# A decoder layer on eight cores: another order for the first group's projections and for the end of the last half

## The chip, the cores and the metric

The kernel runs on one Trainium2 chip, on 8 cores, one batch element each, with no traffic between cores. The metric is the device time of the slowest core in microseconds (us): before the change the median of 3 runs is 978.28 us (977.96 to 978.54).

## What is computed

`x` is 2048 tokens by 1024 per core. One layer, in this order:

```
h   = RMSNorm(x);  [q|k|v|q_r|f_r|i_r|g_r] = h @ W_in
A   = sliding-window attention (8 query heads, 2 key heads, window 128, sinks,
      rotary embedding on 16 of 64 dims)
R   = gated linear recurrence (4 heads of 128, chunks of 64, a state carried on)
x  += concat(RMSNorm(A), RMSNorm_head(R) * silu(g_r)) @ W_out
x  += CrossAttn(RMSNorm(x), RMSNorm(mem))      (4 heads, 256 memory tokens)
x  += SwiGLU(RMSNorm(x));  y = RMSNorm_final(x)
```

## The kernel before, in words

Activations are held transposed (features on partitions, tokens on columns) in four groups of 512 tokens, `X[0..3]`. A weight unit is 128 x 1024 (eight 128 x 128 blocks), so a projection of a group is 8 matmuls of 512 columns (L457; L470 with the operands changed over, 32 of 128 columns, for values), which accumulate in one of eight PSUM banks.

Every engine's instructions are written out by hand, in one function per engine (`pe_program`, `act_program`, `dve_program`, `pool_program`, `sp_program`). An engine takes its instructions strictly in order; semaphores join them, and the class `Buf` keeps for each buffer who filled it last and who gave it back. Dense results go round PSUM banks 0, 1, 2 (`Plan.dense`), so the fourth result waits until the first has been read. PE is TensorE, ACT ScalarE, DVE VectorE, POOL GpSimd (which issues the weight loads), SP SyncE (which issues the loads of x, positions and small tiles).

The first stage is eight halves (`half(hi)`), two per group of tokens. A half has fixed work (recurrence of heads a, b; the rest of the recurrence of the half before, heads c, d; attention of two blocks n0, n1) and ten slots with filler work. Ahead of half 0 the first group needs its own norm (`square`, `sums`, `norm_root`, `scaled`), the rotary tables (`tables`, `sin_tables`) and the projections listed in `QKV`: keys `k`, values `v`, `qr` (the 128 query columns that are rotated), and `q0` to `q3`. A rotation needs the projection, its copy with halves changed over by a matmul (`swap`, L499), cosine and sine, three DVE operations (`rope`, L1408 to L1416), and then SP writes the rotated rows into `KA` and `QA` (`rope_rows`), of which the scores (L705) are made.

In half 7 the filler is `xa` (keys of the cross attention folded with its query weights, L562) and `wout(2, 0..3)` (output projection of group 2, L511). There DVE also scales group 0 for the cross attention (`half_norm(7)`, into `H1`, L1334). Behind half 7, up to the loop over `NIT` items, stands a hand-written passage called the tail here: `hg("g", 14)`, `wout(2, 4..7)`, the recurrence of heads 14 and 15 (`hg_T`, `hg_U`, `hg_A`, `hg_O`; on DVE `hg_rec`, eight chained state steps each, L1457), the norm of the last attention output (`att_sum`, `att_root`, `att_scale`), the first cross scores (`x_scores(0)`, L815) and `xb(0..3)` (values folded with the output weights, L583). Then comes the loop of cross attention, and the SwiGLU.

## Time and profile before

| | |
|---|---|
| median of 3 runs | 978.28 us |
| the profiled execution | 977.35 us |
| its span, first to last instruction, slowest core (5) | 976.3 us |
| spans of the 8 cores | 973.7 to 976.3 us |
| mean granted TensorE clock of the cores | 0.987 to 0.990 |
| TensorE busy | 925.9 us, 95% |
| VectorE, ScalarE, GpSimd busy | 51%, 43%, 16% |

The span is that of one profiled execution on its slowest core; the profiled execution's time has 1.05 us around it. Stretches are given in us from the span's start. In the timeline a row is: start, length, engine, line, operation, output and inputs, count, and in brackets how long the engine had been idle and what ended that.

### The profile page before, as it was taken

Reading aid. Unit: us, or ns where it says so; the run is one execution under the profiler, and the core shown is the slowest. Engines: PE = TensorE matmul, PEld = TensorE weight load, DVE = VectorE, ACT = ScalarE, POOL = GpSimd, SP = SyncE. Lnnn points to the kernel's source line nnn. Section 1 sums busy time; section 2 is a strip of 40 time slices with the busy share of each in tenths; the row PEclk is TensorE's granted clock in tenths of the full one; section 3 lists DMA queues with packets and bytes.
Section 4 is the critical chain, followed back from the end, with each engine's and each line's share of the span. In section 5 each row is a group of like instructions: output and inputs, shape, how many; then the busy total and the mean of one; then the engine's idle time right before and its main releaser. Section 6 shows DMA issues by size and latency. Waiting matters only on the chain.

```text
span 976.3 us, 17099 instructions; the slowest of 8 cores (973.7 to 976.3 us)
## 1 busy us (share of the span) xinstructions
PE 925.9 (95%) x5205; PEld 450.3 (46%) x5205; DVE 500.6 (51%) x909; ACT 423.0 (43%) x739; POOL 153.4 (16%) x311
## 2 busy tenths in 40 slices
PE   4888999999999789999999999999999999999996
PEld 1444475456456344444444444444444444444444
DVE  4268678597585766677683222332111342112377
ACT  3488877977878646555542111000111001111343
POOL 5113343223223241100020000100000000000000
PEclk9989999999999999999999999999999999999999
DMA  9994398653561774300237212221223221000036
GB/s 179 171 231 104 63 133 251 100 88 99 115 88 38 148 120 76 54 1 1 44 54 119 40 28 42 41 38 29 34 44 44 41 38 20 2 0 1 1 117 228
DMA packets 41557, 74.87 MB, mean 77 GB/s; under 512 B 3968, under 2 KB 9856, under 8 KB 41344
## 3 DMA queue, kind: packets, MB, share of 16 engines
q0 software_dynamic: 25488, 45.82, 31.3%
q1 hardware_dynamic: 15984, 27.96, 8.7%
q8 instruction: 48, 0.79, 0.3%
q14 instruction: 37, 0.30, 0.1%
HBM read 109.48 MB, written 9.44 MB: 122 GB/s over the span
## 4 chain that ended last, share of the span: by engine, by line
PE 86%; DVE 5%; issue 3%; ACT 2%; DMA 2%; SPq 0%; DVEq 0%; ACTq 0%; POOL 0%; POOLq 0%
PE PS L933 31%; PE PS L511 16%; PE PS L457 12%; PE PS L815 6%; PE PS L601 5%; PE PS L903 4%; PE PS L470 3%; PE PS L705 1%; PE PS L544 1%; DVE X L1773 1%; PE PS L723 1%; DMA T<-pos 1%; DVE H L1334 1%; PE PS L731 1%; PE PS L425 1%
## 5 line engine op out<-in xcount | busy, mean ns | idle before, releaser
L933 PE MATMUL PS<-HTF,W 128*128 128x512 bf16 x1408 | 304.9, 379 | 0.7 <-DVE HTF L1334 0.7
L933 PEld LDWEIGHTS PS<-HTF,W 128*128 128x128 bf16 x1408 | 137.7, 98 | 167.2 <-issue 1.4
L1299 ACT ACTIVATE GS<-PS 128x512 f32<-128x512 f32 x88 | 52.5, 597 | 345.2 <-PE PS L933 345.2
L1794 POOL DMA_DIRECT2D W<-wu x174 | 92.9, 550 | 556.8 <-PE PS L933 186.6
L1744 DVE TENSOR_TENSOR HID<-PS,GS 128x512 bf16<-128x512 f32 x88 | 60.9, 692 | 230.3 <-PE PS L933 229.2
L457 PE MATMUL PS<-H,W 128*128 128x512 bf16 x576 | 141.5, 389 | 10.1 <-DVE H L1334 5.9
L511 PE MATMUL PS<-HID,W 128*128 128x512 bf16 x480 | 103.9, 379 | 0.0
L1421 DVE TENSOR_TENSOR X<-PS,X 128x512 f32<-128x512 f32 x96 | 66.0, 691 | 72.2 <-PE PS L511 59.2
L457 PEld LDWEIGHTS PS<-H,W 128*128 128x128 bf16 x576 | 54.2, 99 | 76.2 <-issue 23.5
L511 PEld LDWEIGHTS PS<-HID,W 128*128 128x128 bf16 x480 | 47.0, 98 | 56.6
L1803 POOL TENSOR_SCALAR SGB<-ST,LG 128x128 bf16<-128x128 f32 x112 | 46.3, 414 | 102.3 <-DVE ST L1457 91.6
L601 PE MATMUL PS<-XO,W 128*128 128x512 bf16 x256 | 59.8, 379 | 0.6 <-DVE XO L1670 0.6
L815 PE MATMUL PS<-H,W 128*128 128x512 bf16 x256 | 58.2, 379 | 1.2 <-DVE H L1334 1.2
L903 PE MATMUL PS<-HID,W 128*128 128x512 bf16 (+1 forms) x280 | 50.3, 336 | 0.7 <-DVE X L1764 0.6
L1334 DVE SCALAR_TENSOR_TENSOR H<-X,PRM,NR 128x512 bf16<-128x512 f32 x64 | 44.6, 746 | 2.6 <-ACT NR L966 2.3
L470 PE MATMUL PS<-W,H 128*128 128x128 bf16 x640 | 41.9, 229 | 0.2 <-DVE X L1430 0.2
L470 PEld LDWEIGHTS PS<-W,H 128*128 128x128 bf16 x640 | 40.0, 104 | 3.2 <-issue 2.1
L815 PEld LDWEIGHTS PS<-H,W 128*128 128x128 bf16 x256 | 25.0, 98 | 31.9 <-issue 2.3
L601 PEld LDWEIGHTS PS<-XO,W 128*128 128x128 bf16 x256 | 24.9, 98 | 30.0 <-issue 2.1
L903 PEld LDWEIGHTS PS<-HID,W 128*128 128x128 bf16 x280 | 27.0, 98 | 23.0 <-issue 1.3
L1457 DVE SCALAR_TENSOR_TENSOR ST<-ST,LG,PS 128x128 f32<-128x128 f32 x96 | 33.1, 345 | 8.1 <-POOL SGB L1803 3.1
L1311 ACT ACTIVATE FQ<-X 128x512 bf16<-128x512 f32 (+1 forms) x40 | 21.2, 542 | 33.4 <-DVE X L1764 27.1
(144 smaller groups left out, 1044.9 us busy)
## 6 DMA issues: line engine op xcount, KB each, us to landing
W<-wu POOLq DMA_DIRECT2D x158, 256.0 KB, 5.2
X<-xT SPq DMA_DIRECT2D x12, 1024.0 KB, 10.9
yT<-X SPq DMA_DIRECT2D x6, 1024.0 KB, 4.3
W<-wu POOLq DMA_DIRECT2D x16, 224.0 KB, 3.3
X<-xT SPq DMA_DIRECT2D x8, 256.0 KB, 7.3
yT<-X SPq DMA_DIRECT2D x8, 256.0 KB, 2.2
T<-pos SPq DMA_DIRECT2D x4, 256.0 KB, 7.1
MEMX<-memT SPq DMA_DIRECT2D x1, 1024.0 KB, 31.4
```

Of the source, the lines that this page charges most:

```text
L457: mm = pe.matmul(M.PS[pb][:, :], lhsT=w[:, c * 128:(c + 1) * 128], rhs=h[:, c, :], start=c == 0, stop=c == 7)
L470: mm = pe.matmul(M.PS[pb][:, tt * 128:(tt + 1) * 128], lhsT=h[:, c, tt * 128:(tt + 1) * 128], rhs=w[:, c * 128:(c + 1) * 128], start=c == ...
L511: mm = pe.matmul(M.PS[pb][:, :], lhsT=w[:, c * 128:(c + 1) * 128], rhs=src(c), start=c == 0, stop=c == nk - 1)
L601: mm = pe.matmul(M.PS[pb][:, :], lhsT=M.W[:, BSLOT[c], m * 128:(m + 1) * 128], rhs=M.XO[g % 2][:, c, :], start=c == 0, stop=c == 7)
L815: mm = pe.matmul(M.PS[pb][:, :], lhsT=M.W[:, ASLOT[c], a0:a0 + 128], rhs=M.H1[g % 2][:, c, :], start=c == 0, stop=c == 7)
L903: mm = pe.matmul(M.PS[pb][:, 0:n], lhsT=w[:, c * 128:(c + 1) * 128], rhs=M.HID[:, c, g * G + t0:g * G + t0 + n], start=c == 0, stop=c == l ...
L933: mm = pe.matmul(M.PS[pb][:, :], lhsT=w[:, c * 128:(c + 1) * 128], rhs=M.HTF[g][:, c, :], start=c == 0, stop=c == 7)
L1299: act.activation(out=M.GS[pair % 2][:, :], in_=M.PS[pa][:, :], func=AF.Silu).then_inc(*T["act_gate"].tick())
L1334: dve.scalar_tensor_tensor(out=dst[:, c, 0:ncol], in0=src[:, c, 0:ncol], scalar=M.PRM[:, col:col + 1], in1=M.NR[:, 0:ncol], op0=ALU.mult, ...
L1421: dve.tensor_tensor(out=M.X[g][:, m, :], in0=M.PS[pb][:, :], in1=M.X[g][:, m, :], op=ALU.add).then_inc(*T["dve_x"].tick(key))
L1744: dve.tensor_tensor(out=M.HID[:, jj, g * G:(g + 1) * G], in0=M.PS[pa + 1][:, :], in1=M.GS[pair % 2][:, :], op=ALU.mult).then_inc(*T["dve_m ...
L1794: pool.dma_start(out=dst, in_=M.wu[unit_of(key), :, 0:n]).then_inc(*T["w%d" % s].tick())
```

## The change

For the first group of tokens the order is now k, qr, v, q0..q3, with `swap` of k behind qr and `swap` of qr behind v, and seven projections and two swaps have PSUM banks of their own. ScalarE makes its sine tables behind the copies of k and qr. GpSimd starts the weight loads when chunk 3 of x has landed, not chunk 5. In half 7 VectorE no longer scales group 0; it does so in one piece behind the half, followed by the scaling of attention output 6. ScalarE does `att_root(6)` and `hg_exp` sooner there. In the tail `att_sum(7)` and `hg_U(15)` stand ahead of `x_scores(0)` and `att_scale(7)` right behind `hg_rec(15)`. SyncE issues the load of `XVT` ahead of the second half of group 3's x, and GpSimd two `xo` weights ahead of `hg_states(14)`.

```diff
@@ -241,6 +241,10 @@
 XSQ = {0: ("n2", 1), 3: ("n2", 2), 6: ("n2", 3), 9: ("n3", 0), 13: ("n3", 1)}
 QKV = ["k", "v", "qr", "q0", "q1", "q2", "q3"]
 
+QKV0 = ["k", "qr", "v", "q0", "q1", "q2", "q3"]
+BANK0 = {"k": 0, "qr": 1, "v": 2, "q0": 7, "q1": 4, "q2": 2, "q3": 3}
+SWAP0 = {"k": 5, "qr": 6}
+
 
 def slots(hi):
 
@@ -280,7 +284,7 @@
 
 
 def _ring():
-    lst = [(x, 0) for x in QKV[0:6]]
+    lst = [(x, 0) for x in QKV0[0:6]]
     for hi in range(NHALF):
         lst += ring_units(hi)
     return lst + [("wout", 2, m) for m in range(4, 8)] + [("xo", u) for u in range(6)] + [("wout", 3, m) for m in range(8)]
@@ -367,6 +371,12 @@
 
     def dense(self, key):
 
+        if key[0] in QKV and key[1] == 0:
+            self.bank[key] = BANK0[key[0]]
+            return self.bank[key]
+        if key[0] == "swap" and key[2] == 0:
+            self.bank[key] = SWAP0[key[1]]
+            return self.bank[key]
         self.bank[key] = self.turn
         self.turn = (self.turn + 1) % 3
         return self.bank[key]
@@ -838,11 +848,11 @@
 
     pe.wait_ge(*T["in_cst"].at(0))
     sums("n1", 0, 4)
-    for x in QKV:
+    for x in QKV0:
         qkv(x, 0)
+        if x == "qr":
+            swap("k", 0)
         if x == "v":
-            swap("k", 0)
-        if x == "q0":
             swap("qr", 0)
     for hi in range(NHALF):
         half(hi)
@@ -858,13 +868,13 @@
     wout(2, 7)
     hg_A(15)
     hg("g", 15)
+    att_sum(7)
+    hg_U(15)
     x_scores(0)
-    hg_U(15)
     hg_O(14)
     xb(0)
     hg_O(15)
     xb(1)
-    att_sum(7)
     hg_SS(14)
     xb(2)
     hg_SS(15)
@@ -1208,15 +1218,22 @@
             norm_root(*SUMS[hi])
         slot(hi, 2)
         swa_exp(n0, 0)
-        slot(hi, 3)
-        hg_exp(a)
-        swa_exp(n0, 1)
+        if hi < 7:
+            slot(hi, 3)
+            hg_exp(a)
+            swa_exp(n0, 1)
+        else:
+            hg_exp(a)
+            swa_exp(n0, 1)
+            slot(hi, 3)
         slot(hi, 4)
         hg_exp(b)
         swa_exp(n1, 0)
+        if hi == 7:
+            att_root(hi - 1)
         slot(hi, 5)
         swa_den(n0)
-        if hi > 0:
+        if 0 < hi < 7:
             att_root(hi - 1)
         swa_exp(n1, 1)
         slot(hi, 6)
@@ -1238,9 +1255,9 @@
     for c in range(8):
         square("n1", 0, c, 4, M.X[0][:, c, :], x_ready(0, c))
     norm_root("n1", 0)
-    sin_tables(0)
-    for x in QKV:
+    for x in QKV0:
         if x == "v":
+            sin_tables(0)
             va_copy(0)
         else:
             qc_copy(x, 0)
@@ -1253,12 +1270,12 @@
     hg_kdt(15)
     att_sq(7)
     hg_silu("g", 15)
+    att_root(7)
     x_exp(0)
     hg_o2(14)
     xb_copy(0)
     hg_o2(15)
     xb_copy(1)
-    att_root(7)
     xb_copy(2)
     hg_root(14)
     xb_copy(3)
@@ -1579,25 +1596,25 @@
         swa_mask(n0, 1)
         hg_gate(a)
         slot(hi, 4)
-        if hi != 1:
+        if hi not in (1, 7):
             half_norm(hi, ALL[0:2])
         slot(hi, 5)
         slot_rope(hi, 4)
         swa_mask(n1, 0)
         hg_gate(b)
-        if hi != 1:
+        if hi not in (1, 7):
             half_norm(hi, ALL[2:4])
         swa_att(n0)
         swa_mask(n1, 1)
         slot(hi, 6)
-        if hi != 1:
+        if hi not in (1, 7):
             half_norm(hi, ALL[4:6])
         slot(hi, 7)
         swa_att(n1)
         slot(hi, 8)
         if hi > 0:
             hg_out(c)
-        if hi != 1:
+        if hi not in (1, 7):
             half_norm(hi, ALL[6:8])
         slot(hi, 9)
         if hi > 0:
@@ -1630,6 +1647,9 @@
     for hi in range(NHALF):
         half(hi)
 
+    half_norm(7, ALL)
+    for hh in range(4):
+        att_scale(6, hh)
     wout(2, 4)
     wout(2, 5)
     hg_am(14)
@@ -1637,15 +1657,13 @@
     wout(2, 6)
     wout(2, 7)
     hg_am(15)
-    for k in range(4):
-        hg_rec(15, 2 * k, 2 * k + 2)
-        att_scale(6, k)
+    hg_rec(15, 0, 8)
+    for hh in range(4):
+        att_scale(7, hh)
     hg_og(14)
     xb_copy(0)
     hg_og(15)
     xb_copy(1)
-    for hh in range(4):
-        att_scale(7, hh)
     xb_copy(2)
     hg_out(14)
     xb_copy(3)
@@ -1836,8 +1854,8 @@
             load(key)
 
     pool.dma_start(out=M.CB[:, :, :].rearrange("p a b -> p (a b)"), in_=M.cst[:, :]).then_inc(*T["in_cst"].tick(0))
-    pool.wait_ge(*T["in_x05"].at(0))
-    for x in QKV:
+    pool.wait_ge(*T["in_x03"].at(0))
+    for x in QKV0:
         load((x, 0))
     for kind, hd in (("f", 0), ("f", 1), ("q", 0), ("q", 1), ("v", 0), ("v", 1), ("f", 2), ("f", 3), ("q", 2), ("q", 3), ("g", 0), ("g", 1), ("v", 2), ("v", 3), ("g", 2), ("g", 3)):
         load(("hg", kind, hd))
@@ -1849,10 +1867,10 @@
     for u in range(2):
         load(("xo", u))
     pool.wait_ge(*P.qa.take("xw", 3))
-    for u in (6, 7):
+    for u in (6, 7, 2, 3):
         load(("xo", u))
     hg_states(14)
-    for u in range(2, 6):
+    for u in (4, 5):
         load(("xo", u))
     hg_states(15)
     for m in range(8):
@@ -1917,10 +1935,10 @@
     for s in (4, 5):
         sp.wait_ge(*P.w[s].take("xk", held(s)))
     sp.dma_start(out=M.W[:, 4:6, :], in_=M.kvs[:, 0:2048].rearrange("p (a b) -> p a b", a=2)).then_inc(*T["in_xk"].tick(0))
+    sp.wait_ge(*P.att[0].take("xv", 2))
+    sp.dma_start(out=M.XVT[:, :, :].rearrange("p a b -> p (a b)"), in_=M.kvs[:, 2048:4096]).then_inc(*T["in_xv"].tick(0))
     sp.wait_ge(*T["pe_att"].at(("av", 15)))
     x_load("3", 3, 3, 1)
-    sp.wait_ge(*P.att[0].take("xv", 2))
-    sp.dma_start(out=M.XVT[:, :, :].rearrange("p a b -> p (a b)"), in_=M.kvs[:, 2048:4096]).then_inc(*T["in_xv"].tick(0))
     for p, (g, t0, nt) in enumerate(FIN):
         n = 4 if nt == G else 2
         for k in range(0, 8, n):
```

TensorE, from the last sums of the first norm on. `H_48` is the normed group 0, `W` a weight, `KA` keys, `QC_67` the rotated queries; a row of L457 x8 is one projection, L470 x32 the values, L499 a swap. Before:

```order
L425 MATMUL PS<-NQ_137,CB 128x512
L457 MATMUL PS<-H_48,W 128x512 x8
L470 MATMUL PS<-W,H_48 128x128 x32
L499 MATMUL PS<-KA,CB 128x512
L457 MATMUL PS<-H_48,W 128x512 x16
L499 MATMUL PS<-QC_67,CB 128x512
L457 MATMUL PS<-H_48,W 128x512 x56
L705 MATMUL PS<-QA,KA 128x512 x2
```

And now:

```order
L435 MATMUL PS<-NQ_137,CB 128x512
L467 MATMUL PS<-H_48,W 128x512 x16
L509 MATMUL PS<-KA,CB 128x512
L480 MATMUL PS<-W,H_48 128x128 x32
L509 MATMUL PS<-QC_67,CB 128x512
L467 MATMUL PS<-H_48,W 128x512 x64
L715 MATMUL PS<-QA,KA 128x512 x2
```

Each swap now has a whole projection between it and the one whose copy it reads.

VectorE, the end of half 7 and the start of the tail. `H_48` is the scaled group 0, `X_45` group 2 of x (additions of `wout`), `W` a folded weight, `REC_53` recurrence output, `KT` masked scores of the recurrence. Before:

```order
L1518 TENSOR_TENSOR AT_104<-PS,DEN 128x512
L1352 CAST W<-PS 128x2x256
L1479 TENSOR_TENSOR REC_53<-SG_79,RO_77 128x512
L1334 SCALAR_TENSOR_TENSOR H_48<-X_43,PRM,NR 128x512 x2
L1430 TENSOR_TENSOR X_45<-PS,X_45 128x512
L1352 CAST W<-PS 128x2x256
L1479 TENSOR_TENSOR REC_53<-SG_80,RO_78 128x512
L1430 TENSOR_TENSOR X_45<-PS,X_45 128x512 x2
L1436 TENSOR_TENSOR KT_85<-PS,CB 128x512
```

And now:

```order
L1535 TENSOR_TENSOR AT_104<-PS,DEN 128x512
L1369 CAST W<-PS 128x2x256
L1496 TENSOR_TENSOR REC_53<-SG_79,RO_77 128x512
L1447 TENSOR_TENSOR X_45<-PS,X_45 128x512
L1369 CAST W<-PS 128x2x256
L1496 TENSOR_TENSOR REC_53<-SG_80,RO_78 128x512
L1351 SCALAR_TENSOR_TENSOR H_48<-X_43,PRM,NR 128x512 x8
L1546 SCALAR_TENSOR_TENSOR ATT_51<-AT_103,PRM,RA 128x256 x4
L1447 TENSOR_TENSOR X_45<-PS,X_45 128x512 x2
L1453 TENSOR_TENSOR KT_85<-PS,CB 128x512
```

Four pairs of H operations are gone from the half (one shown) and stand as eight, with four ATT operations, ahead of the first two additions of the tail.

TensorE, in the tail, from the last `hg("g", 15)` to `hg_O(14)`. `AQ` belongs to `att_sum`, `VR_82,KD_88` to `hg_U(15)`. Before:

```order
L457 MATMUL PS<-H_49,W 128x512 x8
L815 MATMUL PS<-H_48,W 128x512 x16
L646 MATMUL PS<-VR_82,KD_88 128x128 x8
L669 MATMUL PS<-KT_85,VR_81 128x128
L678 MATMUL PS<-QT_83,SGC_101 128x64
```

And now:

```order
L467 MATMUL PS<-H_49,W 128x512 x8
L752 MATMUL PS<-AQ,CB 128x128 x8
L656 MATMUL PS<-VR_82,KD_88 128x128 x8
L825 MATMUL PS<-H_48,W 128x512 x16
L679 MATMUL PS<-KT_85,VR_81 128x128
L688 MATMUL PS<-QT_83,SGC_101 128x64
```

The state products of head 15 moved ahead of 16 matmuls of scores, and `att_sum(7)`, which stood between `xb(1)` and `xb(2)`, ahead of both.

## Rows read from the trace of the kernel before

**Rows 1.** The page: shares of the chain that ended last, by engine

```profile
PE 86%; DVE 5%; issue 3%; ACT 2%; DMA 2%; SPq 0%; DVEq 0%; ACTq 0%; POOL 0%; POOLq 0%
```

**Rows 2.** Stretches of core 5: length, busy of each engine, granted clock, DMA, GB/s

```profile
200.00:300.00 100.00, 98.37 (x761) 51.60 (x760) 74.39 (x153) 77.11 (x147) 27.74 (x61) 1.00 0.53 100
...
312.00:337.20 25.20, 19.43 (x148) 10.93 (x147) 20.19 (x36) 17.71 (x38) 7.21 (x14) 1.00 0.63 115
337.20:370.40 33.20, 29.75 (x162) 13.46 (x163) 19.66 (x44) 14.38 (x23) 12.21 (x27) 0.90 0.82 136
```

**Rows 3.** Timeline of core 5, projections of the first group up to the first scores

```profile
12.04 11.80 POOL L1794 DMA_DIRECT2D W<-wu  x22 [9.80 <-DMA X<-xT]
...
15.01 0.46 DVE L1378 CAST T<-T 128x512 f32<-128x512 int32 x1 [9.88 <-DMA T<-pos]
...
17.43 5.39 DVE L1334 SCALAR_TENSOR_TENSOR H<-X,PRM,NR 128x512 bf16<-128x512 f32 x8 [0.30 <-issue]
...
23.34 3.60 PE L470 MATMUL PS<-W,H 128*128 128x128 bf16 x32
...
25.70 1.28 ACT L1022 ACT_TABLE_LOAD   x1 [9.46 <-DVE COS L1400]
...
28.99 0.38 PE L499 MATMUL PS<-KA,CB 128*128 128x512 bf16 x1 [2.05 <-ACT KA L1013]
...
29.64 5.30 PE L457 MATMUL PS<-H,W 128*128 128x512 bf16 x16 [0.28 <-DVE T L1408]
...
36.06 0.69 DVE L1416 TENSOR_TENSOR QC<-T,T 128x512 bf16<-128x512 f32 x1
...
40.43 0.59 ACT L995 CAST QA<-PS 128x512 bf16<-128x512 f32 x1 [1.14 <-PE PS L457]
...
47.85 0.50 PE L705 MATMUL PS<-QA,KA 64*128 64x512 bf16 x2 [0.61 <-DMA QA<-QC]
```

**Rows 4.** Stretches of core 5 about the first loads and the clock (columns as in rows 2)

```profile
9.00:12.00 3.00, 2.06 (x4) 0.41 (x4) 0.00 (x0) 2.32 (x4) 0.00 (x0) 1.00 1.08 309
12.00:15.00 3.00, 2.04 (x4) 0.31 (x3) 0.00 (x0) 1.54 (x4) 2.96 (x6) 1.00 0.96 160
...
31.00:32.00 1.00, 1.00 (x4) 0.29 (x2) 0.04 (x1) 0.00 (x0) 0.00 (x0) 0.50 1.10 182
```

**Rows 5.** What TensorE waited for, core 5, 312 to 337.3

```profile
PE PS L457 <- DVE X L1430: 1.9, 1, 1.9
PE PS L562 <- DVE W L1352: 1.3, 2, 0.9
PE PS L689 <- ACT RA L963: 1.1, 1, 1.1
PE PS L705 <- ACT E L1088: 1.1, 1, 1.1
```

**Rows 6.** VectorE by line, core 5, 312 to 337.2

```profile
L1334 DVE SCALAR_TENSOR_TENSOR H<-X,PRM,NR 128x512 bf16<-128x512 f32 x8 | 5.6, 746 | 0.0
```

**Rows 7.** Timeline of core 5, the tail

```profile
337.21 3.42 PE L457 MATMUL PS<-H,W 128*128 128x512 bf16 x8 [1.93 <-DVE X L1430]
...
346.27 1.25 DVE L1457 SCALAR_TENSOR_TENSOR ST<-ST,LG,PS 128x128 f32<-128x128 f32 x3
...
359.13 0.22 PE L669 MATMUL PS<-KT,VR 128*128 128x128 bf16 x1 [2.01 <-DVE EB L1462]
...
360.84 3.17 PE L583 MATMUL PS<-W,XVT 128*128 128x512 bf16 x8 [0.43 <-DVE W L1352]
...
370.43 3.61 PE L815 MATMUL PS<-H,W 128*128 128x512 bf16 x16
```

**Rows 8.** Timeline of core 2, the same passage

```profile
337.31 1.89 PE L457 MATMUL PS<-H,W 128*128 128x512 bf16 x8 [1.93 <-DVE X L1430]
...
354.82 2.00 PE L583 MATMUL PS<-W,XVT 128*128 128x512 bf16 x8 [1.31 <-DMA XVT<-kvs]
...
367.29 3.61 PE L815 MATMUL PS<-H,W 128*128 128x512 bf16 x16
```

## The prediction

> **What bounds the kernel now.** I read the page first, then the stretches, then the timeline of the two places that the change touches, then the waits there. The chain that ended last is TensorE's for 86% [rows 1]: what shortens the kernel is idle time or half-clock time of TensorE, and nothing else. From 200 to 300 us it is busy for 98.37 of 100 us at full clock [rows 2], so in the middle there is nothing to gain or to lose. In half 7, 312 to 337.2, it is busy for only 19.43 of 25.2 us, and from there to `x_scores(1)` at 370.43 for 29.75 of 33.2 us, at a mean granted clock of 0.90 [rows 2]. These two stretches and the first 48 us are the whole case. In between, all loads of x are started by events of the computation, and move with it.
>
> In the first group two things are to be seen [rows 3]. TensorE ends the values near 26.9, then stands 2.05 us until the copy of k, which ScalarE makes only behind the sine tables; these wait 9.46 us for VectorE's cosine. And the clock: the 32 matmuls of the values take 3.60 us, at 1.2 GHz; after the pause TensorE starts at 2.4 GHz, falls back (granted 0.50 from 31 to 32 [rows 4]) and needs 5.30 us for the 16 matmuls of qr and q0 [rows 3]. At full clock they would take 3.5: 16 matmuls of the same size take 3.61 [rows 7], which is 0.215 us each and 1.72 for a projection. q3 ends at 40.4, when ScalarE's copy starts; then come four projections of 1.72, and the scores at 47.85, which waited 0.61 for the transfer of the rotated rows [rows 3].
>
> In half 7 TensorE waits 1.9 + 1.3 us for VectorE (a PSUM bank of `wout(2, 3)` or of a folded weight not yet read), 1.1 for `att_root(6)` and 1.1 for ScalarE's exponentials [rows 5]: 5.4 in all. VectorE is behind because of eight H operations of 746 ns, 5.6 us [rows 6]. The last wait, 1.93 us, stands ahead of `hg("g", 14)` on core 5 and on core 2 alike; on core 5 the clock has fallen there (3.42 us for 8 matmuls), on core 2 not (1.89) [rows 7, 8].
>
> **Part 1, the first group.** k's projection follows the H operations, and its end, 23.4, stays [rows 3]. Then qr at half clock, as long as the values now, 3.6: 27.0. Its successor no longer waits: k's copy (0.6) is long done, so swap 0.2, values 1.9, swap 0.2, and q0 to q3 at 4 x 1.72 = 6.9. That is 36.2 against 40.4, 4.2 us less: 2.05 and 0.28 of waits and the second stretch at half clock. It counts on a clock that is up by 27 and stays, since TensorE has no pause from 23.4 on. If it came up with values and q0 still at half clock (3.4 us), the gain would be 0.8.
> Is something else late? ScalarE copies qr by 27.7, loads the table (1.28), makes sine and cosine (1.3): 30.3, two us later than now. Six VectorE operations of 0.69 (like the 36.06 row [rows 3]) give the rotated qr by 34.7. The copy of q3 is done at 36.8, so they are covered by 2.1 us; SP then issues the last row transfer, which lands as far behind as now.
> Against it stands the earlier start of the weights. Now GpSimd starts at 12.04 [rows 3], and the rate falls from 309 to 160 GB/s [rows 4]. With chunk 3 in place of chunk 5 it starts some 1.75 us sooner (two chunks of 256 KB, at 309 GB/s 1.7 us). What waits behind is the transfer of positions, for which VectorE stood 9.88 us, until 15.01, and then the H operations at 17.43 [rows 3]. Below, the delay is 0 (the norm's own chain hides it); above, the stream of x loses all of the 1.75 us and makes it up at half the rate, 3.5. I take 1.75, one for one. Half of it comes back, since H moves qr behind the rise of the clock: 0.8 net. Part 1: 4.2 - 0.8 = **3.4 us less**, bounds 0 and 4.2.
> The Trainium skill ("DMA: Bandwidth & Descriptors", section "Queues, rings and completion order") says that each DMA engine takes turns between the queues that have work for it, a packet at a time. By that, the load of positions would get half of the engines for 1.75 us longer, a delay of about 0.9, an estimate; the sum would then be 0.4 us better. The rows show a total rate halved, which is worse than taking turns alone, so the rows decide here.
>
> **Part 2, half 7.** Without the H operations VectorE has 20.19 - 5.6 = 14.6 us of work in 25.2 [rows 2, 6], so the 3.2 us of waits for it should go. `att_root(6)` two steps sooner takes the 1.1 of L689, the exponentials ahead of the copy of head 15's values the 1.1 of L705. Of the sum, 5.4, I take **4.8 us**: the ScalarE part may come back partly, since its order only exchanges who is first. Bounds 3.2 (VectorE's part alone) and 5.4.
>
> **Part 3, the tail.** `hg("g", 14)` then starts at 337.2 - 4.8 = 332.4. Does the work that was taken out of the half cost the same behind it? VectorE's list from the last REC of the half to that of head 15: busy 19.66 [rows 2], plus the last REC at 0.7, plus H at 5.6, plus what chained state steps leave between them (3 steps fill 1.25 us at a distance of 0.42 to 0.52 for 0.35 of work [rows 7]; 16 steps, 2.6): 28.6 us in one piece. It starts when the last folded weight can be read, 333.1, and ends at 361.7. TensorE's list is about 26 us at full clock, with stops where VectorE is late: `wout(2, 7)` waits for the addition of `wout(2, 4)`, now behind H and ATT at 341.7 (a stop of 1.3); `hg_U(15)` waits for the end of `hg_rec(14)`, 346.9 (1.1); `xb(1)` for VectorE's first copy, 355.8 (2.0). The 2.01 ahead of `hg_O(15)` [rows 7] goes, since `hg_U(15)` comes before the 3.6 us of `x_scores(0)` and the eight state steps run beside them. So `x_scores(1)` starts at 361.6: 29.2 us behind `hg("g", 14)`, against 33.2 on core 5 and 30.0 on core 2 [rows 7, 8]. Core 5 has two stretches at half clock in its 33.2, 3.42 for 1.89 and 3.17 for 2.0 [rows 7, 8]. With stops of 1.1 to 2.0 us I expect one such stretch, 1.5 us: 30.7. Part 3: 33.2 - 30.7 = **2.5 us**, bounds 0 and 4.0.
> XVT is issued when `wout(2, 7)` has ended, 343.5, and `xb(0)` starts at 351.2. On core 2 it was late by 1.31 [rows 8]; with some 8 us of room it isn't, also with the megabyte of x behind it. That megabyte has to be there at 367, 23 us later.
> Behind `x_scores(1)` nothing changes.
>
> **Sum.** 3.4 + 4.8 + 2.5 = 10.7. The execution took 977.35 us, 1.05 more than its span; the median is 0.93 above it. 978.28 - 10.7 = **967.6 us**. With one part at its end the others at the value taken: 965 to 970.5.
>
> **Rivals.**
> *VectorE binds the tail.* For it: 28.6 us of list in 29.2 of time, so each late step goes straight to the end. If contention or waits add 2.5 us, part 3 gives nothing, and with stops longer, a second stretch at half clock takes 1.5 from part 2: 3.4 + 3.3 = 6.7, 971.6. Against it: VectorE's list is shorter than the 33.2 that the passage takes now.
> *The first group is bound by its transfers.* The scores already wait 0.61 for them [rows 3]; if the first H is late by 3.5 and the clock rises only after qr, values and q0, part 1 gives nothing: 970.9. Against it: the clock's fall came behind a pause that goes.
> *Slower: the clock falls and stays down in the tail.* The mechanism is a list on TensorE with a stop every few us. At half clock its 26 us become 52, which is 22 over the 29.2 reckoned above; those 29.2 would give 12.2 us (3.4, 4.8 and 4.0), so 22 - 12.2 = 10 us slower, 988. It decides from about 12 us lost, which is 24 us at half clock. Against it: core 5, with stops as long, was at a mean of 0.90 in the same passage [rows 2].
> *The half isn't VectorE's.* If ScalarE's order sets half 7, its stops remain under another name and H comes on top in the tail: part 2 gives 0, of H's 5.6 us 3.4 go through to the end and use up part 1: no change, 978.3. Against it: the two largest waits name VectorE [rows 5].
>
> **How the numbers follow.** The forecast has 0.64 (own range 964.5 to 970), the VectorE tail 0.15, the transfers 0.13, no change 0.03, slower 0.03; 0.02 are for something faster still than its range. Within 0.2% (2 us, about what a measurement of this kernel can tell from no change) lies the no-change case. Faster 0.94, same 0.03, slower 0.03. The range, 963.5 to 972.5, takes in the first two rivals.
>
> **What would show it.** Right: no pause on TensorE between k and the first scores, values in 1.9 us, q3's copy near 37; no wait for VectorE in half 7 and 8 matmuls of `hg("g", 14)` in 1.9 us from about 329 (332.4 less part 1); eight H in one row behind the half; `x_scores(1)` at 358. Wrong: the first H later than 19.2, a half-clock stretch over qr, values and q0, ScalarE named for over 2 us in half 7, or `xb` waiting for XVT. The prediction fails if two of the three parts give less than half.

## The result, and the profile after

The changed kernel takes 967.68 us (median of 5 runs) beside 978.48 for the kernel before on the same chip: ratio 0.9901, 95% interval 0.9879 to 0.9923. That is 10.8 us less; 967.6 was forecast, 10.7 less. (Medians are of all executions; the ratios leave out those that something outside the kernel slowed, and where too few are left a single execution is given.)

| | before | after |
|---|---|---|
| profiled execution | 977.35 us | 967.68 us |
| span of the slowest core | 976.3 (core 5) | 966.6 (core 0) |
| spans of the 8 cores | 973.7 to 976.3 | 963.2 to 966.6 |
| TensorE busy | 925.9 us, 95% | 919.3 us, 95% |
| mean granted clock of the cores | 0.987 to 0.990 | 0.992 to 0.994 |

The page of the changed kernel, its span, its busy times and the chain that ended last (before: [rows 1]):

```profile
span 966.6 us, 17099 instructions; the slowest of 8 cores (963.2 to 966.6 us)
...
PE 919.3 (95%) x5205; PEld 447.5 (46%) x5205; DVE 500.6 (52%) x909; ACT 422.9 (44%) x739; POOL 152.8 (16%) x311
...
PE 82%; DVE 6%; DMA 5%; issue 3%; ACT 2%; SPq 1%; POOL 0%; DVEq 0%; ACTq 0%; POOLq 0%
```

TensorE is busy for 6.6 us less with the same number of matmuls: that part is matmuls that no longer run at half clock. But the two pages are of two cores, and core 5 was the one whose clock had fallen most. Over the six cores whose matmuls are all in the trace it is 3.7 us less (923.2 to 919.5); the larger part of the gain is idle time.

Four marks cut the span: the first scores, `hg("g", 14)` (end of half 7), `x_scores(1)` (end of the tail), the end. Starts in us; the mean is worked out from the timelines of all eight cores:

| | slowest core, before / after | less by | mean of 8 cores, before / after | less by |
|---|---|---|---|---|
| first scores | 47.85 / 46.58 | 1.3 | 47.35 / 43.64 | 3.7 |
| from there to `hg("g", 14)` | 289.4 / 284.9 | 4.4 | 290.5 / 285.5 | 5.0 |
| from there to `x_scores(1)` | 33.2 / 29.3 | 3.9 | 31.1 / 29.85 | 1.3 |
| from there to the end | 605.9 / 605.8 | 0.1 | 606.1 / 606.0 | 0.1 |
| sum | | 9.7 | | 10.1 |

The slowest core is another one after the change, and its start was the worst of the eight. So the parts are judged below by the means. Half 7 by itself can be measured more sharply, from `hg("g", 13)`, its last projection ahead of the edits, to `hg("g", 14)`: 32.37 us before (32.36 to 32.39 on the eight cores) and 28.47 after (28.46 to 28.51), 3.9 less. The other 1.1 of the 5.0 lies between the scores and `hg("g", 13)`. (The medians differ by 10.8 and the two profiled executions by 9.7; single executions of one kernel scatter by about 1 us here.)

**The first group.** Timeline of the changed kernel, core 5, the core of [rows 3]:

```profile
14.89 0.43 DVE L1395 CAST T<-T 128x512 f32<-128x512 int32 x1 [9.80 <-DMA T<-pos]
...
17.27 5.39 DVE L1351 SCALAR_TENSOR_TENSOR H<-X,PRM,NR 128x512 bf16<-128x512 f32 x8 [0.31 <-issue]
18.27 8.53 PE L467 MATMUL PS<-H,W 128*128 128x512 bf16 x16 [3.08 <-DVE H L1351]
26.60 0.63 PE L509 MATMUL PS<-KA,CB 128*128 128x512 bf16 x1
27.03 2.03 PE L480 MATMUL PS<-W,H 128*128 128x128 bf16 x32
28.89 0.38 PE L509 MATMUL PS<-QC,CB 128*128 128x512 bf16 x1
29.11 13.98 PE L467 MATMUL PS<-H,W 128*128 128x512 bf16 x64
...
36.27 0.58 ACT L1005 CAST QA<-PS 128x512 bf16<-128x512 f32 x1 [1.14 <-PE PS L467]
...
43.41 0.50 PE L715 MATMUL PS<-QA,KA 64*128 64x512 bf16 x2 [0.32 <-DMA QA<-QC]
```

From k's start at 18.27 TensorE has no pause until the scores. The values take 2.03 us where they took 3.60, the 2.05 us ahead of the swap are gone, and the 64 matmuls behind run at full clock (0.218 us each). Core 0 has the same rows, but starts later and ends on a longer wait. Its timeline:

```profile
17.23 0.43 DVE L1395 CAST T<-T 128x512 f32<-128x512 int32 x1 [12.08 <-DMA T<-pos]
...
19.61 5.39 DVE L1351 SCALAR_TENSOR_TENSOR H<-X,PRM,NR 128x512 bf16<-128x512 f32 x8 [0.30 <-issue]
...
46.58 0.50 PE L715 MATMUL PS<-QA,KA 64*128 64x512 bf16 x2 [1.54 <-DMA QA<-QC]
```

**Half 7 and the tail.** Stretches of the changed kernel, core 5 (columns as in [rows 2]): the middle, half 7, the tail:

```profile
200.00:300.00 100.00, 98.36 (x761) 51.84 (x760) 72.04 (x153) 77.91 (x148) 27.66 (x61) 1.00 0.51 95
305.00:329.00 24.00, 21.90 (x159) 12.20 (x160) 18.09 (x32) 19.23 (x42) 6.93 (x14) 1.00 0.61 100
329.00:360.00 31.00, 27.85 (x172) 13.05 (x171) 25.78 (x54) 17.31 (x28) 12.12 (x27) 1.00 0.99 171
```

The middle is as it was. In half 7 TensorE stands for 2.1 of 24 us (before: 5.8 of 25.2). In the tail the granted clock is 1.00; so it is on all eight cores, where before it was 0.90 to 0.95 on four of them. The tail on core 5:

```profile
327.96 1.89 PE L467 MATMUL PS<-H,W 128*128 128x512 bf16 x8 [0.60 <-DVE X L1447]
...
328.93 5.38 DVE L1351 SCALAR_TENSOR_TENSOR H<-X,PRM,NR 128x512 bf16<-128x512 f32 x8
...
336.64 1.02 PE L521 MATMUL PS<-ATT,W 128*128 128x512 bf16 x4 [0.51 <-DVE X L1447]
...
341.64 0.40 PE L656 MATMUL PS<-VR,KD 64*128 64x128 bf16 x8 [0.71 <-DVE EB L1479]
342.29 3.66 PE L825 MATMUL PS<-H,W 128*128 128x512 bf16 x16 [0.26 <-DVE X L1447]
...
349.99 2.00 PE L593 MATMUL PS<-W,XVT 128*128 128x512 bf16 x8 [0.70 <-DVE W L1369]
...
352.63 2.00 PE L593 MATMUL PS<-W,XVT 128*128 128x512 bf16 x8 [0.43 <-DMA W<-wu]
...
357.15 3.61 PE L825 MATMUL PS<-H,W 128*128 128x512 bf16 x16
```

The brackets are the stops: none is over 0.71 us, where [rows 7, 8] had 1.93, 2.01 and 1.31. The eight H operations stand in one row behind the half. On core 2 one stop is longer. What TensorE waited for there, 329 to 361 (engine, line waited for: us in total, times, longest):

```profile
PE PS L593 <- DMA XVT<-kvs: 1.9, 1, 1.9
```

### The profile page after: what moved, and what is told of

Same layout as the page of the kernel before. It is cut to its first block, busy times and chain, and to the rows that moved or that the text cites. A ratio compares the mean times of both kernels' runs of the same rounds, so it can differ in the third digit from the quotient of the medians.

```text
span 966.6 us, 17099 instructions; the slowest of 8 cores (963.2 to 966.6 us)
## 1 busy us (share of the span) xinstructions
PE 919.3 (95%) x5205; PEld 447.5 (46%) x5205; DVE 500.6 (52%) x909; ACT 422.9 (44%) x739; POOL 152.8 (16%) x311
## 4 chain that ended last, share of the span: by engine, by line
PE 82%; DVE 6%; DMA 5%; issue 3%; ACT 2%; SPq 1%; POOL 0%; DVEq 0%; ACTq 0%; POOLq 0%
PE PS L943 31%; PE PS L521 15%; PE PS L467 10%; PE PS L825 5%; PE PS L611 5%; PE PS L913 4%; DMA X<-xT 3%; PE PS L480 3%; DVE H L1351 1%; PE PS L554 1%; DMA T<-pos 1%; DMA W<-wu 1%; PE PS L715 1%; DVE X L1791 1%; PE PS L733 1%
## 5 line engine op out<-in xcount | busy, mean ns | idle before, releaser
L467 PE MATMUL PS<-H,W 128*128 128x512 bf16 x576 | 139.4, 385 | 10.0 <-DVE H L1351 7.6
L825 PE MATMUL PS<-H,W 128*128 128x512 bf16 x256 | 58.2, 379 | 1.6 <-DVE H L1351 1.2
```

Of the source, the lines that this page charges most:

```text
L467: mm = pe.matmul(M.PS[pb][:, :], lhsT=w[:, c * 128:(c + 1) * 128], rhs=h[:, c, :], start=c == 0, stop=c == 7)
L825: mm = pe.matmul(M.PS[pb][:, :], lhsT=M.W[:, ASLOT[c], a0:a0 + 128], rhs=M.H1[g % 2][:, c, :], start=c == 0, stop=c == 7)
```

## The experiments

Each row gives the median, the ratio to the kernel before on the same chip, and means over the eight cores of one profiled execution: start of the first projection, from there to the first scores, the scores to `hg("g", 14)`, of that the part behind `hg("g", 13)` (half 7), the tail. Single executions of kernels with the same code there differ by about 1 us in the start, by 0.7 to 1 between the scores and `hg("g", 13)`, and in half 7 mostly by less than 0.1.

| run | us | ratio (95%) | k starts | to scores | to g14 | half 7 | tail |
|---|---|---|---|---|---|---|---|
| before | 978.5 | 1 | 18.66 | 28.7 | 290.5 | 32.37 | 31.1 |
| changed | 967.7 | 0.9901 (0.9879 to 0.9923) | 19.09 | 24.6 | 285.5 | 28.47 | 29.85 |
| s1_start_only | 972.5 | 0.9937 (0.9920 to 0.9954) | 18.54 | 24.5 | 289.05 | 32.37 | 31.7 |
| s2_end_only | 972.7 | 0.9943 (0.9924 to 0.9963) | 18.42 | 28.9 | 286.1 | 28.47 | 29.6 |
| s3_pool_x05 | 968.2 | 0.9893 (0.9876 to 0.9910) | 18.82 | 24.2 | 286.1 | 28.82 | 29.5 |
| s4_pos_early | 970.2 | 0.9912 (0.9893 to 0.9932) | 20.18 | 24.5 | 286.3 | 28.49 | 29.6 |
| t1_vector_only | 975.9 | 0.9973 (0.9962 to 0.9984) | 18.45 | 28.2 | 287.7 | 30.24 | 31.8 |
| t2_scalar_only | 977.1 | 0.9991 (0.9981 to 1.0000) | 18.83 | 28.3 | 289.1 | 31.59 | 31.0 |
| t3_tail_old_order | 972.9 | 0.9941 (0.9920 to 0.9961) | 19.36 | 24.6 | 286.0 | 28.47 | 32.4 |
| v1_tables_behind | 968.2 (one execution) | none | 18.42 | 25.2 | 285.5 | 28.47 | 30.0 |
| w2_hold | 968.7 | 0.9893 (0.9876 to 0.9910) | 18.12 | 23.4 | 286.9 | 28.50 | 29.8 |
| w1_hold_tables | 968.3 | 0.9894 (0.9879 to 0.9909) | 18.62 | 24.4 | 286.0 | 28.60 | 30.3 |
| t4_transfers_old | 968.0 | 0.9895 (0.9879 to 0.9912) | 19.54 | 24.35 | 286.3 | 28.48 | 29.2 |
| u1_banks_old | 974.3 | 0.9957 (0.9942 to 0.9972) | 19.49 | 30.6 | 285.3 | 28.48 | 29.7 |

### Each end alone

```diff
@@ s1_start_only, against the kernel before @@
+QKV0 = ["k", "qr", "v", "q0", "q1", "q2", "q3"]    (with BANK0, SWAP0 and the order of the swaps)
-    sin_tables(0)
...
         if x == "v":
+            sin_tables(0)
...
-    pool.wait_ge(*T["in_x05"].at(0))
+    pool.wait_ge(*T["in_x03"].at(0))
```

`s2_end_only` is the kernel before with all the other edits of the change and none of these.

> The kernel before with the first group's changes alone (order k, qr, v, own banks, sine tables later, weight loads behind chunk 3). Theory (three parts that add up, read from the eight cores of the two profiles: first scores at 47.35 us before and 43.64 changed, mean of the cores): first scores near 43.6, the rest of the kernel shifted, 974.6 us (3.7 less). Rival (the start is given back later, because the load queues are full until 80 us): first scores at 43.6 and the later halves as before, 977 to 978.5.

> The changed kernel with the first group as it was before (order, banks, tables, start of the weight loads). Theory: what half 7 and the tail bring by themselves, 5.0 and 1.3 us in the mean of the cores, 972.0 us; hg g 14 starts 5 us sooner than before and x_scores(1) follows it after 29.9 us. Rival (the end only pays because the start moved the clock's stretches): less than 4 us, 974.5 or more.

The start alone gives 6.0 us (978.52 - 972.52), the end alone 5.8; the sum, 11.8, is what the two together gave, 10.8, within the scatter. So the two ends add up, as far as that scatter lets one see. The start alone gives more than my 3.4: in the means 4.3 us by the first scores (47.35 to 43.03) and 1.5 from there to `hg("g", 14)`, half of it by the start of half 1 (`hg_T(0)`, 15.0 to 14.3 us behind the scores); its tail, with the same code as before, took 0.5 longer.

### Which edit of half 7

```diff
@@ t1_vector_only, against the kernel before @@
-        if hi != 1:                  (four places)
+        if hi not in (1, 7):
             half_norm(hi, ...)
+    half_norm(7, ALL)               (behind half 7)
     wout(2, 4)
```

> The kernel before with one edit: in half 7 VectorE no longer scales group 0; the eight H operations stand in one piece behind the half. Theory of the prediction (VectorE's lateness is 3.2 of the 5.4 us of waits in half 7): hg g 14 starts 3.2 us sooner after the first scores than before (290.5 us in the mean of the cores), and the tail gets longer by part of the 5.6 us of H, so the time is 0 to 2 us less. Rival (ScalarE's order sets the half): hg g 14 at most 1 us sooner and the time 2 us or more longer.

```diff
@@ t2_scalar_only, against the kernel before: ScalarE in half 7 only @@
-        slot(hi, 3)
         hg_exp(a)
         swa_exp(n0, 1)
+        slot(hi, 3)
...
         swa_exp(n1, 0)
+        att_root(hi - 1)
         slot(hi, 5)
         swa_den(n0)
-        att_root(hi - 1)
```

> The kernel before with one edit: in half 7 ScalarE takes the exponentials of head 14 ahead of the copy of head 15's values, and att_root(6) ahead of the denominators. Theory: of the two waits of 1.1 us (for RA and for E) about 1.6 go from TensorE, but VectorE's late bank then takes most of it back: hg g 14 0.5 to 1.6 us sooner, time 0.5 to 1.5 us less. Rival (the half is VectorE's alone): the wait of 1.9 us ahead of hg g 14 grows by what the others lose, no change within 0.3 us.

What TensorE waited for in half 7 of `t1_vector_only`, core 5:

```profile
PE PS L689 <- ACT RA L963: 1.1, 1, 1.1
PE PS L705 <- ACT E L1088: 1.1, 1, 1.1
PE PS L457 <- DVE X L1430: 0.6, 1, 0.6
```

And of `t2_scalar_only`, core 5:

```profile
PE PS L457 <- DVE X L1437: 1.9, 1, 1.9
PE PS L562 <- DVE W L1359: 1.9, 2, 1.6
```

Each edit shortens the waits that name its engine in [rows 5]: with VectorE's the 1.9 ahead of `hg("g", 14)` falls to 0.6 and the 1.3 to 0.3, with ScalarE's both 1.1 go. The other engine's don't stay as they were. In `t2_scalar_only` VectorE's grow from 3.2 to 3.8: what ScalarE no longer holds up runs into VectorE's lateness. Half 7 shows the price: VectorE's edit alone makes it 2.1 us shorter (32.37 to 30.24), ScalarE's alone 0.8 in the mean and 1.1 on the best cores (31.59; 31.22 to 32.45), both together 3.9 (`s2_end_only`, 28.47). So the two edits are worth 0.7 to 1.0 us more together than one by one. (The column up to `hg("g", 14)` gives 2.8, 1.4 and 4.4, but 0.5 to 0.7 of each lies ahead of half 7, where these kernels have the code of before.) VectorE's edit alone seems to pay 0.7 in the tail (31.1 to 31.8), for the 5.4 us of H operations that it puts there; kernels with the same tail differ by as much.

### The order in the tail

```diff
@@ t3_tail_old_order, against the changed kernel (TensorE; ScalarE and VectorE likewise) @@
     hg("g", 15)
-    att_sum(7)
-    hg_U(15)
     x_scores(0)
+    hg_U(15)
     hg_O(14)
...
     xb(1)
+    att_sum(7)
```

> The changed kernel with the tail's order as before: x_scores(0) ahead of hg_U(15), att_sum(7) behind xb(1), att_root(7) and att_scale(7) behind the second copies; H and att_scale(6) stay behind the half. Theory (hg_O(15) waits for eight state steps that start only behind x_scores(0); VectorE's list then has a hole in it): x_scores(1) starts 32 us behind hg g 14 in the mean of the cores, not 29.85, time 2 to 2.5 us more, 970. Rival (VectorE's list is as long either way and fills the passage): within 0.7 us of the changed kernel.

The tail takes 32.4 us instead of 29.85. The time is longer by more than that and more than I expected: the median by 5.2 us (972.86), by the ratios 3.9, the profiled execution by 3.5 (971.17). 0.75 of the 3.5 lies ahead of the tail, where the code is the same; what is left beyond the 2.5 isn't explained. What TensorE waited for there, core 5, 329 to 362:

```profile
PE PS L825 <- DVE X L1447: 1.7, 1, 1.7
PE PS L593 <- DMA XVT<-kvs: 1.3, 1, 1.3
PE PS L699 <- ACT RA L973: 0.7, 1, 0.7
```

`x_scores(0)` right behind `hg("g", 15)` comes too soon: its banks are free only when VectorE has added `wout(2, 6)` and `wout(2, 7)`, and VectorE is behind with H. `att_sum(7)` and `hg_U(15)` fill that time with work whose inputs are there. On cores 0, 3 and 7 another 1.5 us goes to the wait of `hg_O(15)` for the eight state steps, as the theory had it; on the five others that wait is 0.2 to 0.9 and `XVT` takes 0.7 to 1.3. The mean says 2.5 us for the new order, with H already moved; with H moved and the order of before, the tail is 1.2 longer than before (31.1 to 32.4).

### Weights sooner or later, positions sooner

```diff
@@ s3_pool_x05, against the changed kernel @@
-    pool.wait_ge(*T["in_x03"].at(0))
+    pool.wait_ge(*T["in_x05"].at(0))
@@ s4_pos_early, against the changed kernel @@
-    pos_load(0)                      (behind chunk 7 of x)
+        if c == 3:
+            pos_load(0)
```

> The changed kernel with the weight loads started behind chunk 5 again. Theory of the prediction (the earlier start delays positions and so the first H by up to 1.75 us and costs 0.8 net): H near 17.3 instead of 18.1 in the mean of the cores, 0.8 us less time, 966.9 us. Rival (the first weight is what the first projection needs; cores 3 and 4 before waited for it): first projection later, time 968 to 969.

> The changed kernel with the load of positions issued between chunks 3 and 4 of x instead of behind chunk 7. Theory: the first H waits for positions plus four table operations; with these early it waits for the norm alone, 0.8 us later than that is now, so H starts near 17.5 in place of 18.1 (core 0 had 19.6 with the norm ready at 17.0); time 0.5 to 1.5 us less, 966.2 to 967.2. Rival (the H start is hidden by the first weight or by the clock, which rises at its own time): no difference within 0.3 us.

`s3_pool_x05`: starting the weights behind chunk 3 makes GpSimd's first issue 1.4 us sooner (11.2 in the mean, 12.6 with chunk 5). The first H is then 0.6 later (18.09 and 17.51), but k's projection only 0.3. The reason stands in the timeline. `s3_pool_x05`, core 5:

```profile
17.23 5.39 DVE L1351 SCALAR_TENSOR_TENSOR H<-X,PRM,NR 128x512 bf16<-128x512 f32 x8 [0.36 <-ACT NR L976]
...
19.19 6.08 PE L467 MATMUL PS<-H,W 128*128 128x512 bf16 x16 [3.54 <-DMA W<-wu]
```

k waits for its own weight here, 1.96 us behind the first H. On four of the eight cores of this run and on three of before that distance is over 1.2 us; in the changed kernel it is 1.00 to 1.01 on every core, the time until the first H is done. But a late first weight costs nothing behind k: each of k's matmuls needs another H operation, and a k that starts late has them ready and catches up. ScalarE's copy of k starts 6.19 us behind the first H in this run and 6.21 in the changed kernel, and before the change the values start 5.76 to 5.92 behind it on all eight cores, whether k had waited or not. So the earlier weights cost 0.6 us at H, k's earlier weight gives none of it back, and the scores come 0.6 later (43.0 and 43.6). In the time it doesn't show (968.2 and 967.7). Over all kernels with the same order of operations there, five executions with chunk 5 and six with chunk 3, the first H starts at 17.26 and 17.96 in the mean.

`s4_pos_early` fell short of my theory, that the load of positions is what holds the start up. Positions came early, and now the last chunks of x were late: the last square of the norm, which on core 0 ends at 15.0, starts at 17.4 on core 4, and in the mean the norm is ready 2.1 us later (19.06 against 16.96). Line of core 4:

```profile
17.41 0.63 ACT L983 ACTIVATE NQ<-X 128x512 bf16<-128x512 f32 x1 [0.71 <-DMA X<-xT]
```

One load of 256 KB put ahead of four others under the stream of weights moved the last of them by more than 2 us. k starts 1.1 us later, and the scores come 1.1 later. The median is 2.5 us higher than the changed kernel's, by the ratios 1.1, and there the intervals overlap: it is no gain, and how much it loses isn't clear.

### Is it H, or the transfers of the rotated rows?

`v1_tables_behind` takes the wait for positions from in front of H: VectorE makes its first four table operations only behind H.

```diff
@@ v1_tables_behind, against the changed kernel @@
-    for k in range(4):
-        tables(0, k)
     dve.wait_ge(*P.h1[0].take(("n1", 0)))
...
     scaled("n1", 0, ALL, M.X[0], M.H1[0])
-    for k in range(4, 8):
+    for k in range(8):
         tables(0, k)
@@ w2_hold, against the changed kernel @@
     for kind, hd in (("f", 0), ("f", 1), ("q", 0), ...):
+        if (kind, hd) == ("v", 1):
+            pool.wait_ge(*T["act_copy"].at(("q3", 0)))
         load(("hg", kind, hd))
```

> The changed kernel with one edit: VectorE's first four table operations of group 0 stand behind the H operations, not ahead of them, so the first H waits for the norm alone and not for positions. Theory: H at 17.1 instead of 18.09 in the mean of the cores (the norm is ready at 16.96), first scores 0.7 to 1.0 us sooner, the cosine 0.5 to 1 us later, which is covered by the projections of q0 to q3; time 966.9. Rival (what the H gains is lost to the clock, which rises at its own time, or to the later cosine): first scores within 0.3 us of 43.64.

> The changed kernel with one edit: from the 13th weight on (hg v 1) GpSimd waits until ScalarE has copied q3, so that the rotated rows don't share the DMA engines with a backlog of weights. Theory (the rows take 6 us only because the weights fill the engines; TensorE has 6.9 us of projections over them): row transfers land in 2 to 3 us instead of 6, the 0.3 to 1.5 us that the scores wait in the changed kernel go: first scores 0.4 us sooner in the mean, and the weights held back are 3 us later but needed later still: 967.2. Rival (the engines' work until 80 us has no slack): a wait for weights or for x shows in halves 0 and 1, time 968.5 or more.

> The same with the table operations behind H. Theory (with the tables behind H the scores are bound by the rotation and its row transfers: they waited 1.0 to 2.4 us; with those landing sooner, what H gained arrives): first scores near 42.5 in the mean of the cores instead of 43.6, time 966.5. Rival as for the kernel with the hold alone: 968.5 or more.

`v1_tables_behind`: the profiled execution took 968.21. The first H is 1.0 sooner (17.05), k 0.7, and the scores start as in the changed kernel (43.58 against 43.64). The gain ended in a new wait, on all eight cores, 0.97 to 2.42 us. Core 2:

```profile
34.85 0.69 DVE L1433 TENSOR_TENSOR QC<-T,T 128x512 bf16<-128x512 f32 x1
35.69 3.32 SPq L1899 DMA_DIRECT2D QA<-QC  x4
...
44.63 0.50 PE L715 MATMUL PS<-QA,KA 64*128 64x512 bf16 x2 [2.08 <-DMA QA<-QC]
```

The rotated queries are ready at 35.5; SP's four row transfers are issued by 39.0, and TensorE gets the last of them at 44.6. Nine microseconds lie between the rotation and the scores, more than TensorE still has projections for. In the changed kernel the same wait stands on six of eight cores, with 0.26 to 1.54 us, and before the change it stood on four, with 0.25 to 0.62.

`w2_hold` makes GpSimd stop after twelve weights until q3's copy, so that the row transfers meet fewer weights. The wait for `QA` is gone on every core (0.5 us in the mean), and from k to the scores it takes 23.4 us against 24.6. Core 0:

```profile
32.63 3.46 SPq L1903 DMA_DIRECT2D QA<-QC  x4
35.07 8.98 POOL L1812 DMA_DIRECT2D W<-wu  x17 [17.63 <-ACT QA L1005]
...
40.64 0.44 PE L715 MATMUL PS<-QA,KA 64*128 64x512 bf16 x2
```

The four row transfers of core 0, `w2_hold` first, then the changed kernel (issue in ns, least/median/most, starts of the first and the last; then their time from issue to landing in us):

```profile
L1903 SPq DMA_DIRECT2D QA<-QC x4: 459/551/1625, 32.6 to 35.5; - x4
DMA to landing us min/median/max: 2.8/3.0/4.7
...
L1901 SPq DMA_DIRECT2D QA<-QC x4: 459/636/1485, 37.0 to 39.7; - x4
DMA to landing us min/median/max: 5.8/6.5/6.8
```

On the eight cores the median is 1.9 to 4.7 us with the weights held and 5.9 to 6.8 without. So it is the weights in the same DMA engines that make the rows slow. The scores start 2.1 us sooner in the mean: 0.5 is the wait, 1.0 comes from a k that started sooner and need not be this edit's, and most of the rest is in k and qr, which ran 0.4 faster. Of that 1.4 is lost again by `hg("g", 14)`, 0.8 of it already by the start of half 1 (15.2 us behind the scores, in the changed kernel 14.4), and the time does not move: 968.7 and 967.7, intervals on top of each other.

`w1_hold_tables` has both edits, and 968.3. It missed what was expected of it, scores at 42.5: they start at 43.0, and on cores 0, 1 and 5 they still wait 1.9 to 3.1 us for `QA`. There the last row transfers were issued after the held weights had started again, and the slowest took 5.9 to 7.2 us to land; on the other five cores the slowest took 1.8 to 4.5, and nothing waits. A start that is one or two us sooner is there to be had at the scores, and none of these kernels turned it into time.

### The two transfers, and the banks

`t4_transfers_old` undoes the two moved transfers. `u1_banks_old` keeps the new order but lets the first group's results go round banks 0, 1, 2.

```diff
@@ t4_transfers_old, against the changed kernel @@
-    for u in (6, 7, 2, 3):
+    for u in (6, 7):
         load(("xo", u))
     hg_states(14)
-    for u in (4, 5):
+    for u in range(2, 6):
...
-    sp.wait_ge(*P.att[0].take("xv", 2))
-    sp.dma_start(out=M.XVT..., in_=M.kvs[:, 2048:4096])
     sp.wait_ge(*T["pe_att"].at(("av", 15)))
     x_load("3", 3, 3, 1)
+    sp.wait_ge(*P.att[0].take("xv", 2))
+    sp.dma_start(out=M.XVT..., in_=M.kvs[:, 2048:4096])
@@ u1_banks_old, against the changed kernel @@
     def dense(self, key):
 
-        if key[0] in QKV and key[1] == 0:
-            self.bank[key] = BANK0[key[0]]
-            return self.bank[key]
-        if key[0] == "swap" and key[2] == 0:
-            self.bank[key] = SWAP0[key[1]]
-            return self.bank[key]
```

> The changed kernel with SyncE's and GpSimd's two moves undone (second half of group 3's x ahead of XVT, xo weights 2 to 5 behind hg_states(14)). Theory: XVT is issued at the same event either way, but the megabyte of x lands earlier and competes with the weights of wout(2, 4..7) instead of with XVT, so the passage changes by less than 0.5 us, time within 0.5 us of the changed kernel; xo 2 and 3 come 8 us later, at 345, and are needed at 353.5: no wait. Rival (transfers are what the tail waits for): xb(1) waits for its weights by 1 us or more and x_scores(1) is 1 us or more later.

> The changed kernel with the first group's results back on the three banks in turn (order k, qr, v kept). Theory (the order alone doesn't do it: v is then given bank 0, which k's rotation holds until the sine tables are made): TensorE stands from the swap of k to about 32.5, some 4 us, and after the pause runs at half clock for some 3 us; first scores 4 us or more later than 43.6, time 971 to 974. Rival (the banks matter little): within 0.7 us of the changed kernel.

`t4_transfers_old`: 968.0 us, no difference from 967.7. The stops change names: cores 1 and 4 wait 1.3 to 1.4 us in `wout` for weights and at most 0.5 for `XVT`, in place of the 0.8 to 1.9 for `XVT` on three cores. The tail is even 0.6 shorter. `XVT` lands 6.0 to 7.1 us behind its issue here and 6.6 to 9.2 in the changed kernel: issued with the megabyte of x behind it, it lands later than with x ahead of it and mostly through. So the move works against what it was made for, by less than the time can show; the two moves bring nothing that can be measured.

`u1_banks_old`: 974.3, 6.6 more. Core 7, the slowest:

```profile
27.24 0.38 PE L503 MATMUL PS<-KA,CB 128*128 128x512 bf16 x1
...
31.64 3.57 PE L474 MATMUL PS<-W,H 128*128 128x128 bf16 x32 [4.02 <-DVE T L1419]
```

The values need a bank that VectorE reads only when it has the cosine. TensorE stands 4.02 us, and the values behind it take 3.57 us, half clock again. The scores come 6.5 us later. Without banks of its own the new order is worse than the old one (30.6 us from k to the scores, before 28.7).

## Why the prediction was right, and where it was not

**Part 1, forecast 3.4, measured 3.7 by the first scores.** The main term holds: from the first H to the scores 30.0 to 25.6 us, 4.4 less where 4.2 was reckoned. Values in 1.95 to 2.03 us, no pause from k to the scores, q3's copy at 36.3 on core 5 ("near 37"). The term against it came out at its size, 0.74 for 0.8, but by other steps. "I take 1.75, one for one" failed: GpSimd started 1.3 us sooner, not 1.75, and the positions and H came 0.74 later. That half of the delay comes back through the clock isn't shown: k and qr together do take 0.4 us less behind the first H than the 9.5 reckoned (values start 9.05 behind it in the mean, 8.4 to 9.8 on single cores), but in `s3_pool_x05`, where H comes 0.6 sooner, they start just as far behind (8.90). k itself starts only 0.43 later, because it waited for its weight on three cores before; as shown above, that wait had cost nothing.

The Trainium skill ("DMA: Bandwidth & Descriptors", section "Queues, rings and completion order") has the DMA engines take turns between queues; the 0.9 us that I had worked out from it and set aside was an estimate for 1.75 us of earlier start. For the 1.3 us that it was, the same working gives 0.65 and one for one 1.3, both estimates. Measured are 0.74 here and 0.7 over the eleven executions above, nearer to the first. It is no proof: the first table operation, which waits for the positions, starts between 14.5 and 16.1 in the mean of kernels whose code is the same up to there.

The step "so they are covered by 2.1 us" left a term out. The rotation was ready in time: on core 5 the rotated rows at 34.6, q3's copy at 36.9. "Lands as far behind as now" held too: the four row transfers land 5.9 to 6.8 us behind their issue (medians of the eight cores), before 5.7 to 6.8. But SP has to issue four of them one behind the other between the rotation and q3's copy, and for that there were 4.3 us before and 2.2 now. On seven cores that was enough, and the scores wait 0 to 0.72 us, before 0 to 0.62. On core 0 the four took 3.49 us to issue, one of them alone 1.49; the last came 0.9 behind q3's copy, the scores waited 1.54, and core 0 became the slowest. Its H at 19.61 is past the 19.2 that I had named as a sign of trouble; on the other seven H starts at 17.3 to 18.1.

**Behind the scores, forecast nothing, measured 1.1 up to `hg("g", 13)`, 0.7 of it in half 0.** From the scores to the start of half 1 (`hg_T(0)`) it takes 14.4 us instead of 15.0, in `s1_start_only` 14.3. The mean granted clock of 42 to 64 us is 0.84 on seven cores before and 0.92 on one; after, it is 0.92 on four. These cores are the fast ones: 12.7 to 14.1 us, the others 14.7 to 15.7, in both kernels. So the 0.7 is the clock's. Why it falls for a shorter time on more cores stays open: `w2_hold` and `s4_pos_early`, with the same new order, have 15.2 and 15.0. The 0.4 behind half 0 is within the scatter of kernels with the same code.

**Part 2, forecast 4.8, measured 3.9.** The sign, the place and the names of the waits were right. What was mis-sized are its two terms, 3.2 for VectorE and 1.6 for ScalarE: alone they are worth 2.1 and 0.8, together 3.9. Each engine's waits were taken as its own price, but while the other engine is late, it takes part of them back. What is left of the 5.4 us of waits on core 5 is the 1.93 ahead of `hg("g", 14)`, of which 0.60 stays on seven cores, 0.3 for a folded weight of VectorE's, and a new 0.4 for one of ScalarE's.

**Part 3, forecast 2.5, measured 1.3 in the mean and 3.9 from slowest to slowest core.** Here two steps failed and partly cancelled. First, "I expect one such stretch, 1.5 us": the clock was granted at 1.00 in the tail on all eight cores, so computed 29.2 stands beside measured 29.2 on core 5. Second, the base: I had read the tail on cores 5 and 2, 33.2 and 30.0, and taken the 33.2; the mean of before was 31.1. The forecast was of the slowest core, and core 5 did lose its half-clock stretches, but what the other seven lose is what the chip then waits for. On the four cores whose clock had stayed at 1.00 before, the tail gained nothing (29.98 before, 30.06 after in their mean); on the four where it had fallen it went from 32.3 to 29.6. So the mean gain of the tail is the clock that no longer falls, which I had not counted on. The new order kept the tail from getting longer with H in it (`t3_tail_old_order`, 32.4).

"XVT is issued when `wout(2, 7)` has ended... with some 8 us of room it isn't [late]" failed. It was issued at 340.4 on core 2 and landed 9.2 us later; 6.6 to 9.2 on the eight cores, and three of them waited 0.8 to 1.9. Their tails are 30.4 to 30.95 long, those of the others 29.2 to 29.6. And it had already been late on six of eight cores before, by 1.3 to 2.0, where I had looked at two.

The stops were sized too large: `wout(2, 7)` 0.51 (1.3 forecast), `hg_U(15)` 0.71 (1.1), `xb(1)` 0.70 (2.0). New were 0.4 to 1.6 us in `xb` for weights on every core. On core 5 the stops come to 3.0 us, and 29.2 less the list's 26 leaves 3.2: that 29.2 was hit is luck, as its terms were others than those written down.

**The sum.** 10.7 forecast and 10.8 measured is closer than its parts are: 3.7 for 3.4, 1.1 for nothing, 3.9 for 4.8, 1.3 for 2.5 in the means, 0.1 behind. The misses cancelled, and that the total fits to 0.1 us is luck. (One part at its end with the others as taken gives 966.1 to 971.0 by the stated bounds, not the 965 to 970.5 written there.)

**The rivals.** VectorE binds the tail: no; it is named at five of seven stops on core 5, but none is over 0.71. Bound by its transfers: in part, as above; 1.5 us on the worst core, and the clock rose in time. Clock down in the tail: the opposite. Half 7 not VectorE's: excluded by `t1_vector_only`, where it is 2.1 us shorter.

## What to carry to other kernels

Read the waits of TensorE in a stretch by name, and remove each with the engine that it names: here the two edits together were worth 3.9 of the 5.4 us of waits. But don't price one engine's waits by themselves: alone the edits were worth 2.1 of 3.2 and 0.8 of 2.2. Measure a stretch between two marks close around it: half 7 repeats to 0.05 us from core to core in both kernels, where the same stretch counted from the first scores scatters by 0.7 and made the edits look additive. When an engine's work is moved out of a tight stretch, the stretch that takes it needs a new order too: without that, the tail with H in it took 0.7 and 1.2 us longer than before (`t1_vector_only`, `t3_tail_old_order`), with it 1.3 less. Read a wait on all eight cores before saying that a transfer has room.
